# A hybrid encoder layer on one core: the recurrence's queries and decay inputs are transposed raw, the sigmoids follow, and attention scores go map by map

## The chip, the core and the metric

The kernel runs on one core of a Trainium2 chip. The metric is the device time of one execution in microseconds (us). TensorE (PE) multiplies and transposes, ScalarE (ACT) applies functions, VectorE (DVE) and GpSimd (POOL) do elementwise work, SyncE (SP) issues most transfers. Each engine has its own queue and works through it in order; between engines only semaphores count.

## The reference, cut to what matters

One layer, for a prompt of 2048 frames and a sample of 64 frames that follow 128 cached ones. Width 1024; four attention heads and four recurrence heads of 128.

```python
xn = rmsnorm(x) * norm_g
qa, ka, va, za, qr, fr, ir, zr = split(xn @ w_in)           # 8 groups of 4 heads x 128

# differential attention, a head has two maps of 64 columns
p_m = softmax(q_m @ k_m.T / 8 + alibi_bias, masked by blocks of 64)
oa  = (p_0 - lam * p_1) @ va

# gated linear recurrence, a head has a state of 128 x 128
log_f = logaddexp(log(lb), log1p(-lb) + log_sigmoid(fr))
key   = (1 - lb) * sigmoid(-fr)
q     = silu(qr)
o_t   = sum over s <= t of (q_t * exp(cum_t - cum_s)) . key_s * ir_s  +  (q_t * exp(cum_t)) @ state
state = exp(cum_last) * state + sum over s of (key_s * exp(cum_last - cum_s)) ir_s

x + concat(rmsnorm(oa) * silu(za), rmsnorm(o) * silu(zr)) @ w_out, then a last rmsnorm
```

`cum` is the running sum of `log_f` in a tile. Keys, values and the last states are outputs too.

## The kernel before, in words

For each of 4 heads the kernel goes over 17 tiles of 128 rows: `t` = 0 to 15 are the prompt, `t` = 16 (`SAMPLE`) the 64 sample frames. Every engine runs its own written-out order for a tile; there is no planner. What one pass over `t` does for the tile is overlapped with what is still to do for the tile before it.

**TensorE, stage (h, t).** `project` (L571) makes 512 columns of half B (`b` = 1, the recurrence's query, forget, input and gate columns) and then 512 of half A (`b` = 0, attention), each over eight `kt` with three products of split float32 (a high part and a low part). Between these matmuls stand, for the tile before: the attention scores `qk` (L691), a *unit* for each chunk `c` of up to 512 keys and each map `m`, from `kt` = `after` of half B on, one a `kt`; in half A at `kt` 2 `rec_scores` (L594, L598, L602), the recurrence's score products; at `kt` 6 the three transposes of the recurrence (L662 to L664). Then `attend` follows: transposes of the combined weights of a chunk (L632), `rec_output` (L611 to L614), transposes of the tile's own queries and keys (L670, L671), products with the values (L641). A tile has one chunk up to `t` = 3 and in the sample, two from `t` = 4, three from 8, four from 12.

**ScalarE.** `recurrence_columns` (L861 to L868): exponential of the negated query and forget columns, exponential of the forget column, `Ln(1 + .)`, exponential: three sigmoids in `rc`; then the value copy, and, behind a wait for GpSimd's `gates`, a copy and an exponential of the gate columns. `softmax_exp` of the tile before, both maps (L921). `copy_decayed_keys` (L830). `copy_recurrence` (L893 to L895) reads the transposed bank `tb`: `lf`, `qt`, `kt_`. Then `attention_columns` (L845 and on) with copies of the turned weights (L882) between, `copy_qk` (L901, L911), `sum_squares`, `decay_exp` (L930), the gates' sigmoids. In the last tile the next head's weights are rounded between these (`split_weights`, L812).

**VectorE.** `recurrence_columns` (L1138 floor, L1139 query times its sigmoid, into `nb`), `sum_scores` of the tile before (L1100, L1107), `combine` (L1196, L1197, and L1199, a chunk at a time: first map minus lambda times second), `accumulate_decay` (the running sum, L1159), `split_qk` (L1117, L1127), `biased_scores` of the tile (L1176 adds the bias and takes the maximum, unit by unit; L1186 negates it), with `finish` (L1147 to L1154) and `apply_decay` (L1205, L1206: the five levels, the decayed keys `kl`) between units.

**GpSimd.** `exponents` (13 subtractions of the running sum, L1408 to L1414), `head_scales`, `apply_decay` of the queries (L1382, L1387), `gates` (L1377, L1378), scaling and splitting of weights (L1339, L1333).

`need(engine, h, name, n)` waits for a semaphore's count. Two banks each of `qkb` and `tb` are used in turn, and `qk_free` and `t_evac` count their releases.

Of the kernel before, what the change touches and what calls it, by code (L numbers as in the profile page):

```python
# [25 lines left out]
P = 128  # L26
D_MODEL = 1024
SEQ = 2048
DEC = 64
PAST = 128  # L30
HEADS = 4
# [12 lines left out]
NX = NS + 2  # L44
HP = P // 2
# [69 lines left out]
def build(nc, x_turned, norm_turned, x_prompt, x_sample, cache_k, cache_v, state_h, w_in, lambda_qk, subln_g, rec_lb,  # L115
# [5 lines left out]
    with ctx:  # L121
# [28 lines left out]
        nb = sb("nb", [P, P])  # L150
# [3 lines left out]
        kt_ = sb("kt_", [P, P])  # L154
# [26 lines left out]
        def raw_piece(weights, b, kt):  # L181
# [49 lines left out]
            pb_free=NT, z_ready=NT, gates=NT, rect_t=NT, qk_t=NT + 1, q_split=NT,  # L231
            t_evac=T_USES, qk_done=2 * NCH, kscore_done=2 * NT, qk_free=QK_USES, neg_max=NT, prob_ready=NT,
            combined=NCH, at_t=NCH, pv_done=NT, cum_ready=NT, dist_ready=NT, decay_ready=NT, k_decayed=NT,
# [4 lines left out]
        PRIME = dict(a_evac=1, pb_free=1, fin_done=1, qk_free=2, t_evac=2, gates=1,  # L238
# [4 lines left out]
                         vector=("a_evac", "pb_free", "fin_done", "qk_free", "fo_add"),  # L243
# [33 lines left out]
        for t in range(NT):  # L277
# [7 lines left out]
            for c in range(len(chunks_of(t))):  # L285
                for m in range(2):
                    qk_use["qk", t, c, m] = len(qk_use)
                    qk_index[t, c, m] = len(qk_index)
                at_index[t, c] = len(at_index)
# [24 lines left out]
        def _(sp):  # L314
# [181 lines left out]
            need(sp, HEADS - 1, "neg_max", NT)  # L496
# [38 lines left out]
        def _(pe):  # L535
# [5 lines left out]
            def project(h, t, first):  # L541
# [5 lines left out]
                after = 2 if len(units) > 2 else 4  # L547
# [7 lines left out]
                for b, kt in steps:  # L555
                    if kt == 0:
                        need(pe, h, ("a_evac", "pb_free")[b], t)
                    if b == 0 and kt == 6:
                        transpose_recurrence(h, t, first)
# [118 lines left out]
            def qk_units(t):  # L678
                return [(c, m) for c in range(len(chunks_of(t))) for m in range(2)]
# [24 lines left out]
            def first_transposes(part):  # L704

                if part == 0:
                    pe.wait_ge(S["mixin0"], 16)
                    need(pe, HEADS - 1, "pb_free", NT)
# [70 lines left out]
        def _(act):  # L779
# [75 lines left out]
            def recurrence_columns(h, t):  # L855
# [4 lines left out]
                scale, minus = xrs[:, t:t + 1], nrs[:, t:t + 1]  # L860
                F(fb[:, 0:2, :].rearrange("p g c -> p (g c)"), pb[:, 0:2 * P], ACT.Exp, scale=minus)  # L861
                link(h, F(fb[:, 2, :], pb[:, P:2 * P], ACT.Exp, scale=scale))
# [610 lines left out]
```

## Time and profile before

| | us |
|---|---|
| median of 3 runs | 1533.54 |
| the runs | 1533.01 to 1533.68 |
| profiled execution | 1533.85 |
| its span in the trace | 1532.1 |
| TensorE busy | 1478.3 |
| ScalarE busy | 966.7 |
| VectorE busy | 876.6 |
| GpSimd busy | 765.7 |

The span runs from the first to the last instruction in the trace; the profiled execution's time has 1.75 us around it. The mean granted clock of TensorE is 0.992 of full speed. Busy time is a sum over stages: an engine can be idle much of the time and still be waited for in each stage, so the waits and the timeline are read beside it.

### The profile page before, as it was taken

What the parts mean: (1) busy time and instruction counts of PE and PEld (TensorE: products, weight loads), DVE (VectorE), ACT (ScalarE), POOL (GpSimd) and SP (SyncE); (2) the same over time, 40 slices, a digit from 0 to 9 for tenths busy, and PEclk for the clock granted to TensorE, in tenths of its full rate; (3) what the DMA queues carried; (4) which work ended last, traced back from release to release, by engine and by line L of the source; (5) the groups of instructions that cost most, each with busy time, mean ns of one, the idle gap of its engine ahead of it and who ended that gap; (6) DMA issues with size and microseconds to landing.
All of it is one profiled execution on the core that took longest, in us unless ns stands there. A gap on an engine that the chain in (4) does not pass through costs nothing.

```text
span 1532.1 us, 26281 instructions
## 1 busy us (share of the span) xinstructions
PE 1478.3 (96%) x8156; PEld 1250.0 (82%) x8156; DVE 876.6 (57%) x2469; ACT 966.7 (63%) x2602; POOL 765.7 (50%) x1819
## 2 busy tenths in 40 slices
PE   5999999999999999999999999999999999899997
PEld 4788888878888888878888888778888888788886
DVE  5466666675555666575555666754555566632332
ACT  6777777787666666786666666866666767511111
POOL 7655665556545655575546655665554335400000
PEclk9999999999999999999999999999999999999999
DMA  8554333252442212114422212124322221244332
GB/s 263 162 166 155 124 125 114 73 145 74 144 141 71 71 67 70 43 66 145 128 86 70 69 67 69 65 65 141 128 70 69 70 68 40 82 143 146 123 123 68
DMA packets 100288, 157.31 MB, mean 103 GB/s; under 512 B 8576, under 2 KB 78592, under 8 KB 91456
## 3 DMA queue, kind: packets, MB, share of 16 engines
q1 hardware_dynamic: 100160, 155.75, 31.1%
q8 instruction: 62, 1.02, 0.3%
q14 instruction: 66, 0.54, 0.1%
HBM read 111.16 MB, written 44.56 MB: 102 GB/s over the span
## 4 chain that ended last, share of the span: by engine, by line
PE 82%; DVE 8%; ACT 3%; issue 3%; POOL 2%; SPq 1%; DMA 1%; DVEq 0%; POOLq 0%; ACTq 0%
PE pab L571 38%; PE qkb L691 8%; PE oar L641 8%; PE qkb L755 6%; PE pab L755 6%; PE qkb L598 4%; PE tb L632 4%; DVE scores L1176 2%; DVE masked L1107 1%; DVE kq L1206 1%; PE qkb L594 1%; PE oar L614 1%; PE tb L742 1%; PE oar L611 1%; PE oar L613 1%
## 5 line engine op out<-in xcount | busy, mean ns | idle before, releaser
L571 PE MATMUL pab<-w_hi,xr 128*128 128x512 f32 x2176 | 783.6, 403 | 10.1 <-DVE w_lo L1037 8.5
L571 PEld LDWEIGHTS pab<-w_hi,xr 128*128 128x128 f32 x2176 | 412.7, 190 | 90.4 <-issue 8.5
L571 PE MATMUL pab<-w_lo,xr 128*128 128x512 f32 x1088 | 427.2, 393 | 0.0
L1408 POOL TENSOR_TENSOR dd<-dd 128x64 f32<-128x64 f32 x340 | 103.9, 306 | 366.6 <-DVE dd L1159 366.3
L571 PEld LDWEIGHTS pab<-w_lo,xr 128*128 128x128 f32 x1088 | 207.0, 190 | 33.5
L1127 DVE TENSOR_TENSOR q<-tb,q 64x128 fp32r<-64x128 f32 x136 | 39.3, 289 | 287.9 <-ACT kp L901 287.0
L691 PE MATMUL qkb<-kp,q 128*128 128x512 f32 (+3 forms) x656 | 186.0, 365 | 8.1 <-DVE mxs L1176 6.4
L921 ACT ACTIVATE scores<-scores,nmx 128x128 f32<-128x128 f32 (+16 forms) x136 | 156.6, 1160 | 17.4 <-DVE nmx L1186 17.4
L691 PEld LDWEIGHTS qkb<-kp,q 128*128 128x128 f32 x656 | 118.5, 188 | 48.7 <-issue 16.3
L861 ACT ACTIVATE fb<-pab,nrs 128x256 f32<-128x256 f32 x68 | 32.3, 475 | 198.7 <-PE pab L571 198.6
L641 PE MATMUL oar<-vv,at 128*128 128x128 f32 x1104 | 152.4, 277 | 0.0
L641 PEld LDWEIGHTS oar<-vv,at 128*128 128x128 f32 x1104 | 136.4, 192 | 2.7 <-ACT at L882 0.9
L1176 DVE CUSTOM_DVE_ANT_0 scores<-qkb,bias,mxs 128x512 f32<-128x512 f32 (+2 forms) x192 | 121.4, 646 | 12.4 <-DVE mxs L1176 5.5
L1176 DVE CUSTOM_DVE_ANT_0 scores<-qkb,bias 128x512 f32<-128x512 f32 (+4 forms) x136 | 84.8, 625 | 73.2 <-PE qkb L691 73.0
L1409 POOL TENSOR_TENSOR dd<-dd 128x64 f32<-128x64 f32 x340 | 104.1, 306 | 0.0
L1387 POOL TENSOR_TENSOR kq<-qt,xx 128x64 f32<-128x64 f32 x340 | 103.5, 339 | 0.0
L882 ACT ACTIVATE at<-tb 128x512 f32<-128x512 f32 (+3 forms) x164 | 87.6, 534 | 23.4 <-PE tb L632 23.2
L1199 DVE SCALAR_TENSOR_TENSOR scores<-scores,cneg 128x512 f32<-128x512 f32 (+4 forms) x164 | 100.6, 662 | 2.4
L1107 DVE TENSOR_TENSOR masked<-masked 128x64 f32<-128x64 f32 x340 | 89.0, 262 | 11.7
L911 ACT ACTIVATE q<-tb 64x128 fp32r<-64x128 f32 x272 | 73.8, 271 | 28.3 <-PE tb L671 25.7
L1319 POOL TENSOR_SCALAR tms<-tsq 128x1 f32<-128x1 f32 x17 | 3.2, 191 | 175.2 <-ACT bias L988 90.2
L1206 DVE TENSOR_TENSOR kq<-kt_,xx 128x896 f32<-128x896 f32 x68 | 88.2, 1296 | 0.0
(161 smaller groups left out, 2834.3 us busy)
## 6 DMA issues: line engine op xcount, KB each, us to landing
xr<-xs SPq DMA_DIRECT2D x51, 1024.0 KB, 5.2
xs<-xr SPq DMA_DIRECT2D x17, 1024.0 KB, 5.0
w_raw<-in_w_in SPq DMA_DIRECT2D x48, 256.0 KB, 6.1
w_raw<-in_x_turned SPq DMA_DIRECT2D x17, 512.0 KB, 4.9
mix<-mx SPq DMA_DIRECT2D x68, 128.0 KB, 2.2
xr<-mix SPq DMA_DIRECT2D x17, 512.0 KB, 5.4
w_raw<-in_x_prompt SPq DMA_DIRECT2D x16, 512.0 KB, 4.2
scores<-in_x_prompt SPq DMA_DIRECT2D x16, 512.0 KB, 4.8
```

Of the source, the lines that this page charges most:

```text
L571: last = mm(pab[:, b, :], x, w[:, kt, 512 * b:512 * b + 512], start=(kt == 0 and part == 0 and w is w_hi), stop=(kt == KT - 1 and part == 1))
L641: last = mm(oar[:, 0, 0:VD], at[0:n, u % 2, b:b + P], vv[0:n, slot, :], start=(c == 0 and j == 0), stop=(c == len(chunks) - 1 and j == len ...
L691: last = mm(qkb[:, u % 2, 0:w], q2[:, m, part, :], kp[:, m, k0:k0 + w], start=(part == 0), stop=(part == 1))
L755: last = mm(bank[:, b, :], x, w[:, kt, 512 * b:512 * b + 512], start=(kt == 0 and part == 0 and w is w_hi), stop=(kt == KT - 1 and part == 1))
L921: last = F(scores[:, m, 0:n], scores[:, m, 0:n], ACT.Exp, bias=nmx[:, m:m + 1], scale=SCALE, accum_out=sums[:, m:m + 1])
L1107: summed = tt(late, late, level, ALU.add)
L1176: v.tensor_tensor_reduce(out=scores[:, m, off:off + w], in0=qkb[:, u % 2, 0:w], in1=bias[:, zero + off:zero + off + w], scale=1.0, scalar= ...
L1199: stt(scores[:, 0, off:off + w], scores[:, 1, off:off + w], cneg[:, 0:1], scores[:, 0, off:off + w], ALU.mult, ALU.add).then_inc(S["combin ...
L1206: tt(kl[:, :, :], kt_[:, :].unsqueeze(1).to_broadcast([P, NS, P]), xx[:, 0:NS, :], ALU.mult).then_inc(S["k_decayed"], 1)
L1387: last = g.tensor_tensor(ql[:, late:late + HP].rearrange("p (b r) -> p b r", r=s), *halves, ALU.mult)
L1408: g.tensor_tensor(o[:, :, 0, :], ref, c[:, :, 0, :], sub)
L1409: g.tensor_tensor(o[:, :, 1, :], c[:, :, 1, :], ref, sub)
```

## The change

- ScalarE copies the recurrence's raw query and forget columns, scaled by the row's norm, to `rq`, and the value and gate columns directly behind. TensorE transposes these two (not three) tiles, at `kt` 2 of half A, ahead of `rec_scores`.
- A new `recurrence_sigmoids` on ScalarE makes the sigmoids from the transposed bank. VectorE's `recurrence_columns` waits for them, sets the floor and makes `qt` from the bank. `log_decay` on ScalarE takes the logarithm behind the floor; `qt` and `kt_` are no longer copied, and `kl` is made with the sigmoid and the scale `lbh` in one instruction.
- Score units go map by map, with a maximum and a semaphore for each map; `softmax_exp` of the first map of the tile before stands ahead of `recurrence_columns`, the second map behind the sigmoids.
- Each chunk's unit waits for the unit ahead of it. `apply_decay` stands ahead of the units in tiles of one chunk. `after` is 4 for two units, 3 for four and six, else 2.
- Five of GpSimd's 13 subtractions (the two widest levels and the first row) go to VectorE, behind the running sum.
- The pieces of the next head's weights in the last tile are put in other places of ScalarE's order.

```diff
@@ PE project
-                after = 2 if len(units) > 2 else 4
+                after = {2: 4, 4: 3, 6: 3}.get(len(units), 2)
-                    if b == 0 and kt == 6:
+                    if b == 0 and kt == 2:
                         transpose_recurrence(h, t, first)
...
-                need(pe, h, "pb_free", t + 1)
-                tr(tb[:, u % 2, 0:P], nb[:, :], ident[:, :])
-                tr(tb[:, u % 2, P:2 * P], rc[:, 1, :], ident[:, :])
-                tr(tb[:, u % 2, 2 * P:3 * P], rc[:, 2, :], ident[:, :]).then_inc(S["rect_t"], 1)
+                need(pe, h, "rec_nat", t + 1)
+                for j in range(2):
+                    last = tr(tb[:, u % 2, P * j:P * j + P], rq[:, j, :], ident[:, :])
+                last.then_inc(S["rect_t"], 1)
...
-                return [(c, m) for c in range(len(chunks_of(t))) for m in range(2)]
+                return [(c, m) for m in range(2) for c in range(len(chunks_of(t)))]
@@ ACT
+                F(rq[:, :, :].rearrange("p g c -> p (g c)"), pb[:, 0:2 * P], ACT.Copy, scale=xrs[:, t:t + 1]).then_inc(S["rec_nat"], 1)
+                F(vr[:, slot3(t), :], pb[:, 2 * P:3 * P], ACT.Copy, scale=xrs[:, t:t + 1])
+                need(act, h, "gates", t)
+                F(zz[:, 1, :], pb[:, 3 * P:4 * P], ACT.Copy, scale=xrs[:, t:t + 1])
+                F(ez[:, 1, :], pb[:, 3 * P:4 * P], ACT.Exp, scale=nrs[:, t:t + 1]).then_inc(S["b_evac"], 1)
+
+            def recurrence_sigmoids(h, t):
+                u = rec_use(h, t)
+                need(act, h, "rect_t", t + 1)
+                F(fb[:, 0:2, :].rearrange("p g c -> p (g c)"), tb[:, u % 2, 0:2 * P], ACT.Exp, scale=-1.0)
+                link(h, F(fb[:, 2, :], tb[:, u % 2, P:2 * P], ACT.Exp))
                 link(h, F(fb[:, :, :], fb[:, :, :], ACT.Ln, bias=1.0))
...
+                F(rc[:, :, :], fb[:, :, :], ACT.Exp, scale=-1.0).then_inc(S["rec_sig"], 1)
...
+            def log_decay(h, t):
+                need(act, h, "rec_floor", t + 1)
+                F(lf[:, :], rc[:, 1, :], ACT.Ln, scale=lbh[:, 1:2], bias=lbh[:, 0:1]).then_inc(S["log_f"], 1)
...
-                        split_weights(h, 1, range(6))
+                        split_weights(h, 1, range(5))
+                    if before:
+                        softmax_exp(*before, 0)
+                    if t == SAMPLE:
+                        split_weights(h, 1, (5,))
                     recurrence_columns(h, t)
-                    if t == SAMPLE:
-                        split_weights(h, 1, (6, 7))
+                    recurrence_sigmoids(h, t)
                     if before:
-                        softmax_exp(*before)
+                        softmax_exp(*before, 1)
...
-                    copy_recurrence(h, t)
+                    log_decay(h, t)
                     if t == SAMPLE:
+                        split_weights(h, 1, (6, 7))
                         split_weights(h, 0, (0, 1))
@@ DVE
-                need(dve, h, "b_evac", t + 1)
...
-                ts(rc[:, 1, :], rc[:, 1, :], FMIN, None, ALU.max)
-                stt(nb[:, :], pab[:, 1, 0:P], xrs[:, t:t + 1], rc[:, 0, :], ALU.mult, ALU.mult).then_inc(S["pb_free"], 1)
+                need(dve, h, "rec_sig", t + 1)
+                ts(rc[:, 1, :], rc[:, 1, :], FMIN, None, ALU.max).then_inc(S["rec_floor"], 1)
...
+                tt(qt[:, :], tb[:, rec_use(h, t) % 2, 0:P], rc[:, 0, :], ALU.mult).then_inc(S["t_evac"], 1)
...
+                for j in WIDE:
...
+                    tt(o[:, :, 0, :], ref, c[:, :, 0, :], ALU.subtract)
+                    tt(o[:, :, 1, :], c[:, :, 1, :], ref, ALU.subtract)
+                tt(dd[:, 0, 0:n], cum[:, n - 1:n].to_broadcast([P, n]), cum[:, 0:n], ALU.subtract
+                   ).then_inc(S["dist_wide"], 1)
...
-                if t == SAMPLE:
+                if len(chunks) == 1:
                     apply_decay(h, t)
...
+                for i, (m, c) in enumerate((m, c) for m in range(2) for c in range(len(chunks))):
...
+                    if c > 0:
+                        need(dve, h, "qk_free", u)
...
+                    if c == len(chunks) - 1:
+                        need(dve, h, "qk_free", u + 1)
+                        ts(nmx[:, m:m + 1], mxs[:, m, c:c + 1], -SCALE, None, ALU.mult).then_inc(S["neg_max"], 1)
+                    if i == 1 and len(chunks) > 1:
                         finish(*before)
-                    if c == 1:
+                    if i == 3:
                         apply_decay(h, t)
...
-                need(dve, h, "prob_ready", t + 1)
+                need(dve, h, "prob_ready", 2 * t + 2)
...
-                tt(kl[:, :, :], kt_[:, :].unsqueeze(1).to_broadcast([P, NS, P]), xx[:, 0:NS, :], ALU.mult
-                   ).then_inc(S["k_decayed"], 1)
+                stt(kl[:, :, :], rc[:, 2, :].unsqueeze(1).to_broadcast([P, NS, P]), lbh[:, 1:2], xx[:, 0:NS, :], ALU.mult,
+                    ALU.mult).then_inc(S["k_decayed"], 1)
```

## Rows read from the trace of the kernel before

**Rows 1.** The profile page, part 1: busy time (share of the span) of each engine.
```profile
PE 1478.3 (96%) x8156; PEld 1250.0 (82%) x8156; DVE 876.6 (57%) x2469; ACT 966.7 (63%) x2602; POOL 765.7 (50%) x1819
```

**Rows 2.** TensorE's waits: total us, times, longest.
```profile
PE qkb L691 <- DVE mxs L1176: 6.4, 15, 1.0
...
PE tb L632 <- DVE scores L1199: 6.1, 7, 1.5
PE qkb L594 <- DVE kq L1206: 5.3, 15, 0.7
```

**Rows 3.** Timeline, all engines, head 1, `t` = 12: start us, us, instruction [idle before].
```profile
565.39 0.40 PE L571 MATMUL pab<-w_hi,xr 128*128 128x512 f32 x1
...
565.62 0.38 PE L594 MATMUL qkb<-kq 128*128 128x128 f32 x2
...
566.50 1.58 ACT L921 ACTIVATE scores<-scores,nmx 128x1536 f32<-128x1536 f32 x1
...
569.79 0.27 PE L662 MATMUL tb<-ident,nb 128*128 128x128 f32 x1
...
570.01 0.27 PE L664 MATMUL tb<-ident,rc 128*128 128x128 f32 x1
...
570.22 2.08 DVE L1199 SCALAR_TENSOR_TENSOR scores<-scores,cneg 128x512 f32<-128x512 f32 x3
570.32 0.46 ACT L893 ACTIVATE lf<-tb,lbh 128x128 f32<-128x128 f32 x1 [0.43 <-PE tb L664]
...
571.51 1.03 PE L632 MATMUL tb<-ident,scores 128*128 128x128 f32 x8
```

**Rows 4.** ScalarE's timeline, head 1, `t` = 4.
```profile
416.99 0.47 ACT L861 ACTIVATE fb<-pab,nrs 128x256 f32<-128x256 f32 x1 [2.55 <-PE pab L571]
417.36 0.36 ACT L862 ACTIVATE fb<-pab,xrs 128x128 f32<-128x128 f32 x1
417.75 0.53 ACT L863 ACTIVATE fb<-fb 128x384 f32<-128x384 f32 x1
418.31 0.52 ACT L864 ACTIVATE rc<-fb 128x384 f32<-128x384 f32 x1
```

**Rows 5.** VectorE's timeline, head 1, `t` = 4.
```profile
417.62 1.08 DVE L1206 TENSOR_TENSOR kq<-kt_,xx 128x896 f32<-128x896 f32 x1
419.64 0.23 DVE L1138 TENSOR_SCALAR rc<-rc 128x128 f32<-128x128 f32 x1 [0.94 <-ACT ez L868]
...
421.28 0.75 DVE L1107 TENSOR_TENSOR masked<-masked 128x64 f32<-128x64 f32 x3
421.94 0.16 DVE L1196 RECIPROCAL rsum<-sums 128x2 f32<-128x2 f32 x1
...
422.39 0.75 DVE L1199 SCALAR_TENSOR_TENSOR scores<-scores,cneg 128x512 f32<-128x512 f32 x1
```

**Rows 6.** Timeline, head 1, `t` = 8: the decayed keys of the tile before.
```profile
486.43 1.52 DVE L1206 TENSOR_TENSOR kq<-kt_,xx 128x896 f32<-128x896 f32 x1
```

**Rows 7.** Timeline, head 1, `t` = 0.
```profile
357.38 0.37 ACT L867 ACTIVATE zz<-pab,xrs 128x128 f32<-128x128 f32 x1 [1.88 <-POOL gate L1378]
...
361.35 0.41 PE L632 MATMUL tb<-ident,scores 128*128 128x128 f32 x2 [0.18 <-DVE scores L1199]
```

**Rows 8.** Groups by line: busy us, mean ns of one, idle before and releaser.
```profile
L1408 POOL TENSOR_TENSOR dd<-dd 128x64 f32<-128x64 f32 x340 | 103.9, 306 | 366.6 <-DVE dd L1159 366.3
...
L1127 DVE TENSOR_TENSOR q<-tb,q 64x128 fp32r<-64x128 f32 x136 | 39.3, 289 | 287.9 <-ACT kp L901 287.0
```

**Rows 9.** Timeline, head 0, `t` = 1: GpSimd's level products and TensorE.
```profile
41.93 3.25 POOL L1387 TENSOR_TENSOR kq<-qt,xx 128x64 f32<-128x64 f32 x5
...
45.29 0.77 PE L594 MATMUL qkb<-kq 128*128 128x128 f32 x2 [3.08 <-issue]
```

**Rows 10.** Windows: us, busy PE, PEld, DVE, ACT, POOL (instructions), granted clock, DMA share, GB/s.
```profile
45.00:50.00 5.00, 4.71 (x18) 4.36 (x19) 2.42 (x11) 2.59 (x9) 2.29 (x5) 0.50 0.53 213
```

**Rows 11.** VectorE's timeline, head 1, `t` = 16.
```profile
659.54 2.47 DVE L1107 TENSOR_TENSOR masked<-masked 128x64 f32<-128x64 f32 x3
```

More of the change, by code:

```diff
@@ L44 @@
 NX = NS + 2
+WIDE = (0, 1)
 HP = P // 2
@@ L915, in copy_qk, with softmax_exp @@
                     high_keys(t_use["cache", t], 0, CACHE_SLOT * P)
-            def softmax_exp(h, t):
+            def softmax_exp(h, t, m):
                 n = keys_of(t)[1]
-                need(act, h, "neg_max", t + 1)
-                for m in range(2):
-                    last = F(scores[:, m, 0:n], scores[:, m, 0:n], ACT.Exp, bias=nmx[:, m:m + 1], scale=SCALE,
-                             accum_out=sums[:, m:m + 1])
-                last.then_inc(S["prob_ready"], 1)
+                need(act, h, "neg_max", 2 * t + m + 1)
+                F(scores[:, m, 0:n], scores[:, m, 0:n], ACT.Exp, bias=nmx[:, m:m + 1], scale=SCALE,
+                  accum_out=sums[:, m:m + 1]).then_inc(S["prob_ready"], 1)
             def decay_exp(h, t):
                 need(act, h, "dist_ready", t + 1)
+                need(act, h, "dist_wide", t + 1)
                 if t > 0 or not (isinstance(h, int) and h == 0):
@@ L994, in _ @@
                 head(h, False)
-            softmax_exp(HEADS - 1, SAMPLE)
+            for m in range(2):
+                softmax_exp(HEADS - 1, SAMPLE, m)
             epi_hi(0, 1)
@@ L1162, in biased_scores @@
+                tt(dd[:, 0, 0:n], cum[:, n - 1:n].to_broadcast([P, n]), cum[:, 0:n], ALU.subtract
+                   ).then_inc(S["dist_wide"], 1)
             def biased_scores(h, t, before):
                 chunks = chunks_of(t)
-                if t == SAMPLE:
+                if len(chunks) == 1:
                     apply_decay(h, t)
                 zero = SEQ - P - P * (t if t < PT else 1)
-                for c, (_, w, off) in enumerate(chunks):
-                    for m in range(2):
-                        u = qk_use["qk", t, c, m]
-                        need(dve, h, "qk_done", qk_index[t, c, m] + 1)
-                        if c > 0:
-                            need(dve, h, "qk_free", u - 1)
-                        apart(dve)
-                        v.tensor_tensor_reduce(
-                            out=scores[:, m, off:off + w], in0=qkb[:, u % 2, 0:w],
-                            in1=bias[:, zero + off:zero + off + w], scale=1.0,
-                            scalar=(mxs[:, m, c - 1:c] if c else -3e38), op0=ALU.add, op1=ALU.max,
-                            accum_out=mxs[:, m, c:c + 1]).then_inc(S["qk_free"], 1)
-                    if c == 0 and len(chunks) > 1:
@@ new lines, in biased_scores @@
+                for i, (m, c) in enumerate((m, c) for m in range(2) for c in range(len(chunks))):
+                    _, w, off = chunks[c]
+                    u = qk_use["qk", t, c, m]
+                    need(dve, h, "qk_done", qk_index[t, c, m] + 1)
+                    if c > 0:
+                        need(dve, h, "qk_free", u)
+                    apart(dve)
+                    v.tensor_tensor_reduce(
+                        out=scores[:, m, off:off + w], in0=qkb[:, u % 2, 0:w],
+                        in1=bias[:, zero + off:zero + off + w], scale=1.0,
+                        scalar=(mxs[:, m, c - 1:c] if c else -3e38), op0=ALU.add, op1=ALU.max,
+                        accum_out=mxs[:, m, c:c + 1]).then_inc(S["qk_free"], 1)
+                    if c == len(chunks) - 1:
+                        need(dve, h, "qk_free", u + 1)
+                        ts(nmx[:, m:m + 1], mxs[:, m, c:c + 1], -SCALE, None, ALU.mult).then_inc(S["neg_max"], 1)
+                    if i == 1 and len(chunks) > 1:
@@ L1398, in exponents @@
             def exponents(h, t):
-                n = P if t < PT else DEC
                 need(pool, h, "cum_ready", t + 1)
```

64 lines of the change are left out of this document (28 added, 36 removed).

## The prediction

> **What bounds the kernel now.** I read the summary of busy time first: TensorE is busy in 96% of the span, no other engine in more than 63% [rows 1]. So time can only come out of TensorE's own work (here: 68 transposes of one tile) or out of the gaps between its instructions, and new work on another engine costs nothing as long as TensorE does not come to wait for it. Next the list of what TensorE waits for [rows 2]. Three lines bear on this change: 6.4 us before score products (L691, for a buffer that VectorE frees), 6.1 us before the transposes of the combined weights (L632, for VectorE's `combine`), 5.3 us before the recurrence's score products (L594, for `kl`, VectorE's L1206). Then the timelines, to see in which stages these fall and how narrow the margins are elsewhere. I call a stage the work on one tile `t` of a head, and count time from its first L594.
>
> A stage with a long history: L594 at 565.62, the three transposes at 569.79, the first combined block's transposes at 571.51 [rows 3]. TensorE never waits there, but VectorE's combine begins at 570.22, 0.75 us for one block and 2.08 for three [rows 3, 5]: its first block is ready about 0.5 us before TensorE wants it. That margin is what the change spends.
>
> **The change part by part.** *Fewer transposes.* The transposes start 0.11 us apart, 569.79 to 570.01 for two steps [rows 3]. One of three goes in 68 stages: 7.5 us, if nothing else fills the place.
>
> *The turned chain.* Before, VectorE could multiply the level scores (`sum_scores`) as soon as the floor was set, long before the transposes. Now its queue opens with the wait for the sigmoids of the transposed tile, and `sum_scores` and `combine` stand behind that wait, and TensorE's L632 and the level sums that L611 reads wait for them. From the first transpose (time 0, now at `kt` 2): the second starts at 0.11; ScalarE's first reading of the bank came 0.31 after the last transpose's start (570.01 to 570.32 [rows 3]), so at 0.42. The four sigmoid instructions were 0.37, 0.39, 0.56 and 0.52 us apart from the one to the next or in length [rows 4]; the first two lose their pointer operand, and of two instructions of the same size the one with two pointers (L893, scale and bias) takes 0.46 where the one with one (L862, scale) takes 0.36 [rows 3, 4]; I take 0.09 off each: 1.66 in all, done at 2.08. Floor and `sum_scores` took from 419.64 to 421.94, with the old L1139 where the new query product stands: 2.30, to 4.38. Reciprocal and `cneg` 0.45 (421.94 to 422.39), first block 0.75 [rows 5], a semaphore's 0.1: ready at 5.68. The second map's exponential, 1.58 us [rows 3], ends at some 3.9 and does not bind. TensorE used to be at L632 5.89 after L594 (565.62 to 571.51 [rows 3]); without one transpose it is there at 5.78. The first block is 0.10 early. The second follows 0.67 later ((2.08 − 0.75)/2 [rows 3, 5]) at 6.35, while four transposes take TensorE from 5.78 to 6.22: a wait of about 0.13, for which I take 0.2, as two more engines hand over on this path. So from `t` = 8 the transpose saved is lost again: +0.09 in 32 stages is +2.9; in the 12 stages of `t` = 5 to 7 it is mostly kept, −0.08, −1.0. Together **+2**. The bounds: −4.8 (44 × 0.11, no wait) and +10 (pointer prices, below).
>
> The Trainium skill ("ScalarE: Activation LUTs", section "What ACT_TABLE_LOAD costs") gives an ACTIVATE with immediate operands 186 ns plus 0.833 per element, some 93 ns for each pointer operand, and the same 93 as overlap; by it the first exponential would be 0.40 us long, where the row with a pointer has 0.47, and the sum would move by less than 0.05 a stage.
>
> *Short stages.* In the 16 stages of `t` = 1 to 4 TensorE waited at L594 in nearly all (15 waits [rows 2]; the `kl` that began at 417.62 took to 418.70 [rows 5]). Now `apply_decay` stands ahead of the score units there, and two transposes ahead of L594. I let the whole 5.3 go, and the third transpose's 16 × 0.11 = 1.8, since combine is one block: **−7.1**. Bound above: −1.8.
>
> *Two-chunk stages.* The score units are now given out one `kt` later (four units, `after` 3 for 2), and `apply_decay` still stands behind the fourth. Its three matmuls of 0.23 (565.39 to 565.62 [rows 3]) are 0.7; the maximum's own scaling and the wait of each unit on the one ahead add 0.3. At its latest `kl` ended at 487.95 (486.43 + 1.52 [rows 6]), just as TensorE came; 1 us later, less the two transposes' 0.22, is a wait of up to 0.75; where `kl` takes 1.08 [rows 5] it is 0.3. I take 0.65 a head: **+2.6**, from 0 to 8.
>
> *Trailing units.* Of the 6.4 us before L691 [rows 2] I give back **1.7**: with the short last chunk of the first map in fourth place VectorE is less behind at the end of the row. Bounds 0 and 6.4.
>
> *The first tile of heads 1 to 3.* There ScalarE waits for GpSimd's gates (1.88, `zz` at 357.38 [rows 7]), and the sigmoids were ahead of that wait. Now they stand behind it: `zz` and `ez` at 0.27 each (0.37 less the 0.10 by which such instructions overlap, 416.99 + 0.47 against 417.36 [rows 4]) to 357.92, sigmoids 1.66, floor and sums 2.30, 0.45, and one short block 0.5: 362.8. TensorE came to L632 at 361.35 [rows 7]. A new wait of 1.5 in three heads: **+4.6**. Lower bound 0, if the gates come sooner.
>
> *The last tile.* VectorE's sums run there beside GpSimd's `w_lo` and take 2.47 us for three instructions that elsewhere take 0.75 [rows 5, 11]; this makes the 1.5 us waits at L632. They now start later, which costs up to 1.1, but two of the weight pieces come after `log_decay`, so that GpSimd pauses, which gives up to 1.2. I take −0.3 a head: **−1.2**, from −4.8 to +4.4.
>
> *Subtractions.* GpSimd loses five of thirteen at 0.306 us, VectorE gets them in 287.9 us of idle time before it splits the queries [rows 8], 4.2 us a stage: nothing, except at the **start**. There TensorE stood for 3.08 us before L594, with GpSimd's products the last to come, at 45.18 (41.93 + 3.25 [rows 9]), and for the next 5 us the granted clock was 0.50, the lower level [rows 10]. GpSimd ends 1.5 us sooner; of the half clock, which costs half of 5 us, I count 1.0: **−2.5**, from 0 to −6.
>
> The raw copies and the first map's exponential ahead of them lie in ScalarE's wait for the columns (2.55 us at 416.99 [rows 4]). If it were late by more than the distance to `kt` 2, the transposes would wait too.
>
> **Sum:** −7.1 + 2 + 2.6 − 1.7 + 4.6 − 1.2 − 2.5 = −3.3. The profiled execution took 1533.85 (span 1532.1), 0.3 over the median of 1533.54. The sum against it gives 1530.55, and as a median 1530.2. A measurement of this kernel can tell about 0.2%, 3.1 us, from no change: the forecast stands just at that edge. Its own range is 1526 to 1535.
>
> **Rivals.** *A, slower: VectorE's queue.* Mechanism: everything behind the sigmoid wait. Price: if the sigmoids cost what they do with pointers, or one more hand-over is paid, by 0.18 a stage, the first block comes at 5.86, after TensorE, and each of 44 stages pays 0.18: +7.9, 1538. It decides from 0.15 a stage on. For it: a margin of only 0.10. Against: TensorE's wait at L594 in some stages gives the chain time.
>
> *B, TensorE alone counts.* All transposes are kept (−7.5), the L594 waits and the idle at the start go (−8.9), trailing units −1.7, with no new wait: −18, 1515. For it: 96% busy. Against: the gates row [rows 7] and the second block.
>
> *C, no net change.* The start stays: VectorE's added subtractions and GpSimd's run side by side and slow each other, as in the last tile [rows 11], so that the products come no sooner and the low clock stays: the sum is then −0.8 and the time 1532.7. The Trainium skill ("GPSIMD Engine Reference", section "8. Key points") says that GpSimd shares its SBUF interfaces with VectorE and contends with instructions that have two SBUF inputs; 2.47 against 0.75 agrees, and the subtractions are of that kind, which would make it 1532.7.
>
> **How the numbers follow.** The forecast 0.35, A 0.25, B (or most of the way to it) 0.20, C 0.20. Faster by over 0.2%: 0.6 of the forecast's share, all but a little of B, a little of C: 0.46. Within 0.2%: the rest of the forecast, most of C, a little of A: 0.31. Slower: 0.23. The range runs from short of B, 1518, to A with the start not improved, 1541.
>
> **What would show it.** Right: no L594 wait in `t` = 1 to 4; L632 waiting for VectorE by 0.1 to 0.2 from `t` = 8 on, mostly before its second block; a 1.5 us wait at L632 in the first stage of heads 1 to 3; L594 at the start some 1.5 us sooner. Wrong: sigmoids much shorter or longer than 1.66; the first block late in every stage (A); no L632 waits at all (B); transposes that wait for the raw copy, which would mean that the first map's exponential is late, and which I give no price.

## The result, and the profile after

The changed kernel takes 1552.65 us (median of 4 runs, 1551.53 to 1554.89) against 1533.28 for the kernel before in the same comparison: ratio 1.0132, 95% interval 1.0118 to 1.0146. It is slower by 19.4 us where I forecast 3 faster, and above my whole range. The profiled execution took 1552.52, its span is 1550.8.

The page's busy time of each engine, to be read beside [rows 1]:

```profile
PE 1475.3 (95%) x8088; PEld 1244.9 (80%) x8088; DVE 964.0 (62%) x2877; ACT 957.5 (62%) x2534; POOL 672.8 (43%) x1479
```

TensorE has 68 instructions fewer and 3 us less work; what came is idle time. Its waits, beside [rows 2] (source lines are shifted: L633 is the old L632, L595 the old L594, L692 the old L691; L664 holds the recurrence's transposes):

```profile
PE tb L633 <- DVE scores L1218: 25.7, 21, 2.5
PE tb L664 <- ACT rq L861: 10.6, 5, 8.6
PE qkb L692 <- DVE mxs L1196: 10.5, 27, 0.9
...
PE qkb L595 <- DVE kq L1225: 3.0, 9, 0.5
```

The wait for the combined weights went from 6.1 to 25.7, for the scores' bank from 6.4 to 10.5; the keys' wait (L595) fell from 5.3 to 3.0, and none of the 3.0 is in tiles 1 to 4, where the 5.3 were; all of it is new, in tiles 6 to 8. Of L664's 10.6 the 8.6 stand at the very start, where the old transposes waited 6.3.

Where this happened is seen by taking, in both traces, the time from the start of one tile's query transposes (L670, after: L671) to that of the next tile, and adding the differences over the four heads. A row so holds the score units of the tile before: those of tile 15 are in the row of tile 16. The column to the right is what the terms of the prediction that fall there add to.

| tiles | after − before, us | predicted |
|---|---|---|
| 0 (heads 1 to 3) | +4.6 | +4.6 |
| 1 (with the start) | −6.5 | −9.6 with 2 to 4 |
| 2 to 4 | +1.4 | |
| 5 to 12 | +2.0 | |
| 13 to 15 | +5.8 | +2.9 with 5 to 12 |
| 16 | +10.8 | −1.2 |

The table sums to 18.1; the start before the first of these transposes adds 0.7. So the last tile alone is over half of it, tiles 13 to 15 are another third, and the short tiles gave far less than they should. One number depends on the execution: of tile 1's −6.5, head 0 has −4.1, and there the low clock of [rows 10] did not come (1.00 from 45 to 51 us). In the profiled executions of two kernels below that are the same up to there (the weight pieces put earlier; GpSimd waits for the combine) it came (0.50 or 0.51), and that tile is 3.5 us longer than here.

**The short tiles.** ScalarE's timeline in tile 2 of head 1:

```profile
389.12 0.47 ACT L861 ACTIVATE rq<-pab,xrs 128x256 f32<-128x256 f32 x1
389.49 0.36 ACT L862 ACTIVATE vr<-pab,xrs 128x128 f32<-128x128 f32 x1
391.56 0.37 ACT L864 ACTIVATE zz<-pab,xrs 128x128 f32<-128x128 f32 x1 [1.70 <-POOL gate L1397]
391.82 0.36 ACT L865 ACTIVATE ez<-pab,nrs 128x128 f32<-128x128 f32 x1
392.07 0.38 ACT L870 ACTIVATE fb<-tb 128x256 f32<-128x256 f32 x1
```

and TensorE's in the same tile:

```profile
390.29 0.38 PE L664 MATMUL tb<-ident,rq 128*128 128x128 f32 x2
...
397.09 0.41 PE L633 MATMUL tb<-ident,scores 128*128 128x128 f32 x2 [0.91 <-DVE scores L1218]
```

The transposes started at 390.29, so the sigmoids could have begun some 0.4 later; they began at 392.07, because the gate columns ahead of them in ScalarE's queue waited 1.70 for GpSimd. This is the wait of [rows 7], in a tile where I had not counted it. Before the change, in the same tile, the sigmoids stood ahead of the gate columns, and these came to the head of the queue just as GpSimd's gates ended, at 387.37. ScalarE:

```profile
387.40 0.37 ACT L867 ACTIVATE zz<-pab,xrs 128x128 f32<-128x128 f32 x1
```

and GpSimd:

```profile
385.91 1.46 POOL L1378 TENSOR_TENSOR gate<-zz,gains 128x256 f32<-128x256 f32 x1
```

**The last tile.** VectorE's timeline in tile 16 of head 1:

```profile
664.10 1.17 DVE L1144 TENSOR_SCALAR rc<-rc 128x128 f32<-128x128 f32 x1 [1.44 <-ACT rc L875]
...
666.62 0.75 DVE L1115 TENSOR_TENSOR masked<-masked 128x64 f32<-128x64 f32 x3
...
667.48 1.05 DVE L1216 SCALAR_TENSOR_TENSOR cneg<-sums,rsum,lam 128x1 f32<-128x1 f32 x1
668.56 3.71 DVE L1218 SCALAR_TENSOR_TENSOR scores<-scores,cneg 128x512 f32<-128x512 f32 x4
```

GpSimd's in the same stretch (`w_lo` are the low parts of the next head's weights, one for each piece that ScalarE has rounded):

```profile
661.39 3.79 POOL L1352 TENSOR_TENSOR w_lo<-w_raw,w_hi 128x512 fp32r<-128x512 f32 x3
667.20 2.53 POOL L1352 TENSOR_TENSOR w_lo<-w_raw,w_hi 128x512 fp32r<-128x512 f32 x2 [2.02 <-ACT w_hi L813]
```

and TensorE's:

```profile
670.43 1.75 PE L633 MATMUL tb<-ident,scores 128*128 128x128 f32 x8 [2.54 <-DVE scores L1218]
```

The level sums are quick now, 0.75 for three where [rows 11] has 2.47: GpSimd paused, as I forecast. But its pause ends at 667.20, and the two last low parts (about 1.3 us each) fall on the reciprocal's product (1.05 us for one column, 0.22 at other times) and on the first block of the combine; another lies on the floor (1.17 for 0.23). Then the clock (windows of the engines' busy time; the granted clock is the third number from the end):

```profile
668.00:671.00 3.00, 0.57 (x4) 0.45 (x4) 2.96 (x4) 1.19 (x4) 1.73 (x2) 0.96 0.00 0
671.00:674.00 3.00, 3.00 (x16) 2.94 (x15) 2.97 (x7) 2.65 (x7) 0.12 (x1) 0.50 0.01 3
```

After the 2.54 us without work TensorE ran for three us at the lower of its two levels, so the wait is paid more than once.

### The profile page after: what moved, and what is told of

The parts are those of the page before. It is cut to its first block and busy times, and to the rows that moved or that the text cites. A ratio compares the mean times of both kernels' runs of the same rounds, so it can differ in the third digit from the quotient of the medians.

```text
span 1550.8 us, 26263 instructions
## 1 busy us (share of the span) xinstructions
PE 1475.3 (95%) x8088; PEld 1244.9 (80%) x8088; DVE 964.0 (62%) x2877; ACT 957.5 (62%) x2534; POOL 672.8 (43%) x1479
## 5 line engine op out<-in xcount | busy, mean ns | idle before, releaser
L572 PE MATMUL pab<-w_hi,xr 128*128 128x512 f32 x2176 | 764.2, 399 | 10.1 <-DVE w_lo L1045 8.5
L1428 POOL TENSOR_TENSOR dd<-dd 128x64 f32<-128x64 f32 x204 | 64.6, 317 | 384.6 <-DVE dd L1167 384.5
L692 PE MATMUL qkb<-kp,q 128*128 128x512 f32 (+2 forms) x656 | 185.6, 364 | 11.2 <-DVE mxs L1196 10.5
L692 PEld LDWEIGHTS qkb<-kp,q 128*128 128x128 f32 x656 | 119.0, 188 | 52.1 <-issue 13.4
L1196 DVE CUSTOM_DVE_ANT_0 scores<-qkb,bias,mxs 128x512 f32<-128x512 f32 (+3 forms) x192 | 124.6, 649 | 38.1 <-PE qkb L692 19.7
L633 PE MATMUL tb<-ident,scores 128*128 128x128 f32 x552 | 85.0, 279 | 26.2 <-DVE scores L1218 25.7
L1218 DVE SCALAR_TENSOR_TENSOR scores<-scores,cneg 128x512 f32<-128x512 f32 (+4 forms) x164 | 105.6, 692 | 2.4
L633 PEld LDWEIGHTS tb<-ident,scores 128*128 128x128 f32 x552 | 64.0, 143 | 46.0 <-issue 41.4
L1413 POOL TENSOR_SCALAR ms<-ssq 128x2 f32<-128x2 f32 x68 | 13.0, 192 | 196.9 <-ACT junk L895 196.9
L846 ACT ACTIVATE qn<-pab,xrs 128x128 f32<-128x128 f32 x68 | 24.9, 366 | 115.6 <-PE pab L572 115.6
L1144 DVE TENSOR_SCALAR rc<-rc 128x128 f32<-128x128 f32 x68 | 19.1, 281 | 119.5 <-ACT rc L875 119.3
L915 ACT ACTIVATE q<-tb 64x128 fp32r<-64x128 f32 x272 | 73.7, 271 | 28.3 <-PE tb L672 25.7
```

The lines of the kernel that those rows point to most:

```text
L572: last = mm(pab[:, b, :], x, w[:, kt, 512 * b:512 * b + 512], start=(kt == 0 and part == 0 and w is w_hi), stop=(kt == KT - 1 and part == 1))
L633: last = tr(tb[0:n, u % 2, b:b + P], scores[:, 0, chunks[c][2] + b:chunks[c][2] + b + n], ident[:, :])
L692: last = mm(qkb[:, u % 2, 0:w], q2[:, m, part, :], kp[:, m, k0:k0 + w], start=(part == 0), stop=(part == 1))
L915: F(q2[HD * place:HD * place + HD, m, 0, :], tb[rows, u % 2, 0:P], ACT.Copy)
L1196: v.tensor_tensor_reduce(out=scores[:, m, off:off + w], in0=qkb[:, u % 2, 0:w], in1=bias[:, zero + off:zero + off + w], scale=1.0, scalar= ...
L1218: stt(scores[:, 0, off:off + w], scores[:, 1, off:off + w], cneg[:, 0:1], scores[:, 0, off:off + w], ALU.mult, ALU.add).then_inc(S["combin ...
```

## The experiments

Each kernel is the changed one with the edits shown, unless it says otherwise. All ratios are against the kernel before, run on the same chip beside them; its median lay between 1531.4 and 1532.9. Where a text says by how much two kernels differ in a tile, it is by the tile table, made for them.

**Sigmoids ahead of the gate columns.**

```diff
@@ ACT head: the gate columns are a function of their own
                     recurrence_columns(h, t)
+                    if t > 4:
+                        gate_columns(h, t)
                     recurrence_sigmoids(h, t)
+                    if t <= 4:
+                        gate_columns(h, t)
```

> The changed kernel, but in tiles 0 to 4 the sigmoids of the transposed tile stand ahead of the gate columns (copy and exponential that wait for GpSimd's gates) on ScalarE. Theory G: in these tiles the sigmoids are late because they are queued behind that wait; then TensorE's waits before L633 in tiles 0 to 4 (4.7 us a head, 18.7 in all) nearly vanish and the time falls by 13 to 18, to 1535 to 1540. Rival D, the turned chain is too long by itself (my case A): the waits stay at two thirds or more, and the time falls by 5 at most, to 1548 or more.

Measured: 1534.86, ratio 1.0015 (1.0004 to 1.0027), 17.8 us less than the changed kernel. ScalarE in tile 2, head 1, and TensorE's wait over the execution:

```profile
382.82 0.38 ACT L873 ACTIVATE fb<-tb 128x256 f32<-128x256 f32 x1 [0.85 <-PE tb L664]
...
384.39 0.35 ACT L867 ACTIVATE zz<-pab,xrs 128x128 f32<-128x128 f32 x1
```

```profile
PE tb L633 <- DVE scores L1225: 9.9, 5, 2.5
```

The sigmoids now wait for the transposes alone, the gate copy behind them for nothing, and 15.8 of the 25.7 us are gone; by the tile table, 15.7 us come out of tiles 0 to 4 (5.4 of them out of tile 0). Theory G holds; the chain by itself (my case A) is not what costs there. The profiled execution is also 3.1 shorter in tile 16, where nothing was edited; this is the clock (last section).

**The weight pieces put earlier in the last tile.**

```diff
-                        split_weights(h, 1, range(5))
+                        split_weights(h, 1, range(7))
...
-                        split_weights(h, 1, (5,))
+                        split_weights(h, 1, (7,))
...
-                        split_weights(h, 1, (6, 7))
```

> The changed kernel, but in the last tile pieces 5 and 6 of the next head's weights are rounded ahead of the first map's exponential and piece 7 right behind it, none behind the decay's logarithm. Theory P: GpSimd's last two pieces run beside VectorE's combine there and slow it (0.8 for the reciprocal's product, 1.0 for the first block); without that TensorE's wait at L633 of 2.5 falls to about 0.7, four times: 7 us less, 1545. Rival D, the wait is the length of the turned chain, and the pieces only slow the level sums instead: 0 to 2 us less, 1550 to 1552.

Measured: 1554.34, ratio 1.0121 (1.0091 to 1.0150): no gain. VectorE in tile 16 of head 1:

```profile
666.54 1.13 DVE L1143 TENSOR_SCALAR rc<-rc 128x128 f32<-128x128 f32 x1 [1.46 <-ACT rc L875]
...
667.79 0.41 DVE L1107 TENSOR_TENSOR masked<-qkb,causal 128x256 f32<-128x256 f32 x1
668.24 1.95 DVE L1114 TENSOR_TENSOR masked<-masked 128x64 f32<-128x64 f32 x2
...
671.34 0.22 DVE L1215 SCALAR_TENSOR_TENSOR cneg<-sums,rsum,lam 128x1 f32<-128x1 f32 x1
```

and GpSimd:

```profile
659.24 10.86 POOL L1351 TENSOR_TENSOR w_lo<-w_raw,w_hi 128x512 fp32r<-128x512 f32 x8
```

The product is at 0.22 again, but two level sums take 1.95 (0.49 after the change): GpSimd's eight low parts, now without a pause, lie on the floor and the sums instead. The wait at L633 there fell only from 2.5 to 2.2. This forecast of theory P was wrong in its size; it left open whether contention or length is behind the wait, since the edit moved the contention and did not take it away.

**GpSimd waits for the combine.**

```diff
@@ POOL head, last tile
-                        split_weights(h, 1, range(KT))
+                        split_weights(h, 1, range(5))
+                        need(pool, h, "combined", at_index[t - 1, len(chunks_of(t - 1)) - 1] + 1)
+                        split_weights(h, 1, range(5, KT))
```

> The changed kernel with one edit: in the last tile GpSimd makes five of the eight low parts of the next head's weights at once and waits for the end of VectorE's combine before the other three. Theory P: what makes TensorE wait 2.5 at L633 there is GpSimd's work beside VectorE's floor (1.2 for 0.2) and combine (1.0 for 0.2, 1.7 for 0.75), so the wait falls below 0.5 and with it the low clock that follows it (1.6 more): 9 to 16 us less, 1537 to 1544. Rival D, the turned chain is too long there even undisturbed: the wait stays at 1.5 or more, 0 to 5 us less.

Measured: 1541.52, ratio 1.0059 (1.0043 to 1.0076), 11 us less. VectorE in tile 16 of head 1, and TensorE's waits:

```profile
663.55 0.23 DVE L1144 TENSOR_SCALAR rc<-rc 128x128 f32<-128x128 f32 x1 [1.44 <-ACT rc L875]
...
665.99 0.22 DVE L1216 SCALAR_TENSOR_TENSOR cneg<-sums,rsum,lam 128x1 f32<-128x1 f32 x1
666.24 2.74 DVE L1218 SCALAR_TENSOR_TENSOR scores<-scores,cneg 128x512 f32<-128x512 f32 x4
```

```profile
PE tb L633 <- DVE scores L1218: 10.7, 14, 1.9
...
PE pab L731 <- DVE kp L1125: 4.8, 1, 4.8
...
PE qkb L692 <- issue: 2.6, 3, 0.9
```

and the clock behind it (third number from the end):

```profile
669.00:672.00 3.00, 2.92 (x26) 2.72 (x25) 2.97 (x5) 3.00 (x9) 2.94 (x2) 1.00 0.06 14
```

With no GpSimd work beside it the same chain is in time: tile 16 takes 14.9 us less over the four heads, and 15 us of the L633 wait go, 9.9 of them in tile 16. The low clock behind that wait goes too: after the change it lasted some 3.4 us in each head, which at half speed is 1.7, so some 6.8 of the 14.9. Theory P holds, and the length of the turned chain is not the cause. Some is given back: 1.8 at L731 after the last head, and new waits at L692 in tile 0, where VectorE's split of the queries and keys now comes late.

**The score units' place.**

```diff
-                after = {2: 4, 4: 3, 6: 3}.get(len(units), 2)
+                after = {2: 4, 6: 3}.get(len(units), 2)
```

> The changed kernel with after = 2 for four units, as before the change. Theory K: TensorE's waits at L595 in tiles 6 to 8 (1.6 us a head) come from the fourth unit and so the decayed keys being one kt later; they vanish, 4 to 6 us less, 1547 to 1549. Rival S, the keys are late because each unit waits for the unit ahead and for two maxima: the waits stay at half or more, 0 to 3 us less.

Measured: 1548.48, ratio 1.0094 (1.0074 to 1.0113), 4.2 less. The waits of L595 for the keys, 3.0 us, are gone from the list, and tiles 6 to 8 are 2.9 shorter. Theory K holds; that the rest of the 4.2 is the edit's is not shown.

**The keys behind the third unit.**

```diff
-                    if i == 3:
+                    if i == (2 if len(chunks) == 4 else 3):
                         apply_decay(h, t)
```

> The changed kernel, but in tiles of four chunks VectorE makes the decayed keys behind the third score unit instead of the fourth. Theory L: the waits at L692 in tiles 13 to 15 (3.8 us a head) come from the 1.57 us of the decayed keys standing between the short fourth unit and four full ones; they fall by 0.3 to 0.5 a tile, 4 to 6 us less. Rival S, they come from each unit's wait for the unit ahead (0.17 each): 0 to 1 us less, and the first map's exponential, now later, could cost a wait before the transposes.

Measured: 1544.18, ratio 1.0070 (1.0046 to 1.0094), 8.5 less. What was in the way is in the changed kernel's VectorE timeline, tile 14 of head 1 (the fourth unit, the keys, the fifth unit):

```profile
609.91 0.48 DVE L1196 CUSTOM_DVE_ANT_0 scores<-qkb,bias,mxs 128x256 f32<-128x256 f32 x1 [0.18 <-issue]
...
610.57 1.57 DVE L1225 SCALAR_TENSOR_TENSOR kq<-rc,lbh,xx 128x896 f32<-128x896 f32 x1
612.06 0.68 DVE L1196 CUSTOM_DVE_ANT_0 scores<-qkb,bias 128x512 f32<-128x512 f32 x1
```

and TensorE's wait with the keys earlier:

```profile
PE qkb L692 <- DVE mxs L1196: 2.5, 8, 0.8
```

10.5 became 2.5. In the old order four full units stood ahead of the keys, and two full and two short ones behind; map by map the short one of the first map comes fourth, and three full ones and a short one stand behind the keys. Theory L holds. The 8.5 are above my 4 to 6, but not all of it is the keys': tiles 13 to 15 are 3.7 shorter and tile 16 5.1, and in tile 16 two heads ran at full clock that had the lower level after the change, some 1.7 each. Without that the table gives 5.4.

**Four edits together**, the ones above but the weight pieces.

> The changed kernel with four edits: sigmoids ahead of the gate columns in tiles 0 to 4, after = 2 for four units, decayed keys behind the third unit in tiles of four chunks, and GpSimd's wait for the combine in the last tile. If the four causes are separate, their gains add: 18 + 4 + 8 + 9 or more from 1552.7, so 1514 or less; if the gains of the separate runs share the clock, 1516 to 1522. Rival: a wait hidden behind those removed comes up (the transposes for the raw copy, L664; L595 for the keys), 1524 or more.

Measured: 1522.93, ratio 0.9939 (0.9923 to 0.9956). Added up the four gains are 41.6; together they give 29.7. TensorE's waits show where a part of the rest went:

```profile
PE tb L664 <- ACT rq L861: 11.9, 5, 8.0
...
PE pab L731 <- DVE kp L1132: 4.8, 1, 4.8
PE qkb L692 <- issue: 3.9, 3, 1.4
```

In tile 0 of heads 1 to 3, where every queue is behind the last tile's weights, L692 waits 1.3 for the split of the queries and keys and L664 1.05 for the raw copy. Against the changed kernel these three lines give back 7.0 of the 11.9. Another part was counted more than once: in the profiled executions of three of the single edits (the sigmoids, `after`, the keys) two heads had the full clock in tile 16, some 3 us, which the edit of GpSimd gives in all four. The time is just above my second case, 1516 to 1522. Tile 0 is still 1.9 us a head longer than before the change.

**The subtractions given back to GpSimd**, on top of the four edits.

```diff
-WIDE = (0, 1)
+WIDE = ()
```

> As the kernel with the four edits, but the subtractions of the two widest levels are GpSimd's again (12 of 13 there). Theory of the prediction: they are hidden either way but at the start, where GpSimd's products come 1 us later: 0 to 3 us slower. Rival: VectorE's share costs it at L633 or L692 in some tiles, so that giving it back makes the kernel 1 us or more faster.

Measured: 1532.25, ratio 1.0004 (0.9994 to 1.0013): 9 us slower than the four edits, well over my 3. TensorE in tile 0 of head 2:

```profile
676.37 0.41 PE L664 MATMUL tb<-ident,rq 128*128 128x128 f32 x2 [2.92 <-ACT rq L861]
...
679.04 0.63 PE L572 MATMUL pab<-w_lo,xr 128*128 128x512 f32 x1
679.47 1.05 PE L572 MATMUL pab<-w_hi,xr 128*128 128x512 f32 x2
```

The transposes wait 2.92 for the raw copy there, and the matmuls behind them start 0.43 apart (679.04 to 679.47), about half the speed (0.23 in [rows 3], 565.39 to 565.62). By the tile table 6.5 us come in tile 0 of heads 2 and 3 and another 5 in tiles 1, 3 and 4 of head 0, with 4 less elsewhere; from tile 5 to 15 next to nothing changes. Of the 6.5, some 5.1 are the low clock: 0.50 for some 3.4 us in head 2 and 6.8 in head 3, none of it in the kernel with the four edits. So the move of the subtractions is hidden in the long tiles, as I had counted it, and on top of the four edits worth far more than 1.5 where GpSimd is behind. What it is worth in the changed kernel itself is not shown.

**The first map's exponential behind the sigmoids**, on top of the four edits.

```diff
@@ ACT head
-                    if before:
-                        softmax_exp(*before, 0)
...
                     if before:
+                        softmax_exp(*before, 0)
                         softmax_exp(*before, 1)
```

> As the kernel with the four edits, but the first map's exponential stands behind the sigmoids with the second. If the turn needs it ahead, combine waits for 3 to 4 us of exponentials after the sigmoids: first block at 7.0 or later in tiles 12 to 16 where TensorE comes at 5.8, waits at L633 of 0.5 to 1.5 in 36 tiles, 20 to 45 us slower. Rival: TensorE is held up elsewhere in those tiles, 5 us slower at most.

Measured: 1550.35, ratio 1.0121 (1.0104 to 1.0137): 27 slower. TensorE's wait:

```profile
PE tb L633 <- DVE scores L1224: 21.9, 24, 1.5
```

24 waits of up to 1.5, all in tiles 11 to 16; with the four edits alone the line has 1.0 in 3. So the exponential ahead of the columns is worth 27 us here, nearly all that the four edits gain.

**The raw copy first in tile 0**, on top of the four edits.

```diff
-                    if before:
+                    if before and t > 0:
                         softmax_exp(*before, 0)
...
                     recurrence_columns(h, t)
+                    if before and t == 0:
+                        softmax_exp(*before, 0)
```

> The kernel with the four edits, and in tile 0 of heads 1 to 3 the raw copy stands ahead of the first map's exponential. Theory R: TensorE's wait of 1.05 before the transposes (L664) there is ScalarE standing in that exponential's wait for the maximum; it goes, 3 us less, 1520. Rival S: the keys and queries that L595 needs come just as late, the wait moves there, 0 to 1 us less.

Measured: 1523.63, ratio 0.9946 (0.9932 to 0.9960): no different from the four edits. L664's waits in heads 1 to 3 are gone, but tile 0 is shorter by 0.5 to 0.9 a head only, 2.0 in all: more than rival S's 1, less than theory R's 3. L595 has new waits of 0.3 in two heads, so only a part of the wait is seen to move there.

**Six pieces at once**, on top of the raw copy first.

```diff
-                        split_weights(h, 1, range(5))
+                        split_weights(h, 1, range(6))
...
-                        split_weights(h, 1, range(5, KT))
+                        split_weights(h, 1, range(6, KT))
```

> As the run before, but GpSimd makes six of the eight low parts at once in the last tile and two behind the combine. Theory Q: the three behind it push VectorE's split of the queries past TensorE's call for the scores in tile 0 (L692, 1.3 a head); with two the wait falls by about 0.8, while the sixth slows floor or level sums by up to 1.1 and gives back a wait at L633: between 2 us less and 3 us more than the run before. Rival: neither matters, within 1 us.

Measured: 1519.42, ratio 0.9914 (0.9900 to 0.9927), the fastest kernel of the study. Tile 0 loses another 1.0 in heads 2 and 3; L633 in the last tile waits 0.5 more on average. By the ratios that is some 0.3% or 4 to 5 us less than the run before, outside my range of 2 less to 3 more; the two traces show 2.4 less in tile 0 and 1.8 more in tile 16, so most of the gain is not traced.

**The kernel before, with the keys first in short tiles.**

```diff
@@ DVE biased_scores of the kernel before
-                if t == SAMPLE:
+                if len(chunks) == 1:
                     apply_decay(h, t)
...
-                    if t < SAMPLE:
-                        apply_decay(h, t)
```

> The kernel before, with one edit taken from the change: in tiles of one chunk VectorE makes the decayed keys ahead of the score units. If the 5.3 us before L594 in tiles 1 to 4 come from the keys' place in VectorE's queue and the turn is not needed for it, they go: 1526 to 1529. Rival: the units come later and the softmax behind them makes TensorE wait at L632 instead: 0 to 2 us less.

Measured: 1524.70, ratio 0.9950 (0.9936 to 0.9963). This is below my 1526 to 1529. One edit of a few lines gives what my sum had under short tiles: its tiles 1 to 4 are 9.9 us shorter than before, 7.5 of it in heads 1 to 3. Another 2.7 are in tile 1 of head 0, that of [rows 9]; there the low clock of [rows 10] came earlier, from 29 to 39 us, so they are not shown to be the edit's. Its list of TensorE's waits has no L594 for VectorE any more.

**The kernel before, with two edits**: that one, and GpSimd's wait for the combine with six pieces ahead of it.

```diff
-                        split_weights(h, 1, range(KT))
+                        split_weights(h, 1, range(6))
+                        need(pool, h, "combined", at_index[t - 1, len(chunks_of(t - 1)) - 1] + 1)
+                        split_weights(h, 1, range(6, KT))
```

> The kernel before with two edits: decayed keys ahead of the score units in tiles of one chunk, and in the last tile GpSimd makes six low parts at once and two behind VectorE's combine. If GpSimd's work beside the level sums is what makes TensorE wait 1.5 at L632 there, the wait falls to 0.6 or less (ScalarE's exponentials then end last), 3 to 5 us less than the run with the first edit alone, 1520 to 1522, as fast as the mended kernel with the turn (1519 to 1524), so that the turn itself gains nothing here. If the pieces behind the combine cost tile 0 as much as they save, or the wait is due to the exponentials, 1524 to 1527.

Measured: 1528.96, ratio 0.9980 (0.9969 to 0.9991): slower than with the first edit alone, and above both my ranges. The waits:

```profile
PE qkb L594 <- POOL kq L1385: 7.4, 3, 3.1
...
PE qkb L594 <- issue: 2.8, 2, 2.2
...
PE tb L632 <- DVE scores L1197: 1.4, 4, 0.4
```

L632's 5.8 fell to 1.4 as in the better case, but in tile 0 of heads 1 to 3 TensorE now stands for 2.1 to 2.2 before L594, for GpSimd's products (the 3.1 is that of the start; the list puts head 1's 2.2 down to issue, but GpSimd's products end 0.1 before it too), and two of these waits were followed by matmuls 0.43 apart: tile 16 is 3.6 shorter and tile 0 9.9 longer than with the first edit alone, some 5.1 of it the low clock. The gain moved into a worse wait. The forecast that both orders would end equal is not borne out: the mended kernel with the turn is at 0.9914, the old order with what I could add to it at 0.9950. They differ in more than the turn, so this says that the changed kernel can be made to pay, not how much of it is the turn. The mended kernel's trace against that of the old order with the first edit alone shows where: tiles 1 to 6 of heads 1 to 3 are 0.1 to 0.2 shorter each, about a transpose; tiles 8 to 12 are 0.4 longer in all, tiles 13 to 15 2.1 longer; tile 16 is 4.4 shorter. So the transpose saved is kept in short tiles and lost in long ones, much as the sum had it, and the largest gain of the mended kernel is in the last tile.

## Why the prediction was wrong

The step that failed most is the term for the last tile: −1.2, bounds −4.8 to +4.4; measured +10.8. I counted GpSimd's pause as time for the level sums and its end at no price, and took +1.1 a head as the most the later sums could cost. The runs show GpSimd's last pieces on the floor and on the combine, a wait of 2.5 a head, and a low clock behind it, some 1.7 a head, which I had no term for. With those pieces out of the way the term is −4.1 (10.8 − 14.9), near my lower bound.

The second is the short tiles: −7.1 and −2.5 for the start; measured −5.1 for tiles 1 to 4. The waits that I counted on did go. But the turned chain had a cost there that I put at nothing: I saw ScalarE's wait for the gates stand ahead of the sigmoids, but only in tile 0. In tiles 1 to 4 the same wait was there, covered by the sigmoids that then ran before it. Edited, those tiles are 10.3 us shorter than after the change, 15.4 shorter than before it. So the cost left out was 10.3, and that the row is only 4.5 off is partly luck: the gain itself was larger than my sum. The keys' place alone gives 7.5 in heads 1 to 3 of the old order, where the waits sum to some 4; why it gives more than the waits is not shown. The start's share is not settled either: its score products begin at 44.17 where they began at 45.29, 1.1 sooner and not 1.5, and the low clock that I priced came in some executions of equal code there and not in others.

The third is the trailing units: −1.7 predicted; tiles 13 to 15 are 5.8 longer. I valued the tail of the row and not the units around the decayed keys, which now stand ahead of full blocks: 3.7 of the 5.8 go with that edit. Some 1.8 are TensorE's new 0.2 a tile before the second combined block, of the size that I had forecast but only from tile 13 on, not from tile 8 (eight transposes take 1.27 in tile 14, shown below, and 1.03 in [rows 3]).

What held: tile 0 is +4.6 as predicted, with a wait of 1.6 at L633 in heads 1 to 3 where I had 1.5. That the sum agrees to a tenth is luck: beside it stand 0.4 to 0.6 a head at L664 for the raw copy, a wait that I named and gave no price. The sigmoids take 1.66 as summed, from 615.25 to 616.91 in ScalarE's timeline of tile 14, head 1:

```profile
615.25 0.38 ACT L870 ACTIVATE fb<-tb 128x256 f32<-128x256 f32 x1 [1.61 <-PE tb L664]
...
616.39 0.52 ACT L875 ACTIVATE rc<-fb 128x384 f32<-128x384 f32 x1
```

The first is 0.38 long, where the Trainium skill ("ScalarE: Activation LUTs", section "What ACT_TABLE_LOAD costs") gives 0.40 as an estimate from its figures: the trace agrees. TensorE goes from the transposes to the first combined block in 5.74, with 5.78 predicted:

```profile
614.83 0.39 PE L664 MATMUL tb<-ident,rq 128*128 128x128 f32 x2
...
620.57 1.27 PE L633 MATMUL tb<-ident,scores 128*128 128x128 f32 x8
```

So the long tiles 5 to 12, which I feared most, cost 2.0, less than the 2.9 that `after` = 2 takes out of tiles 6 to 8 again (my term for the two-chunk tiles was 2.6, with bounds to 8). Rival A came out on its side, slower, but not by its mechanism: no tile from 5 to 12 waits at L633 for more than about 0.1.

## What to carry to other kernels

When work is moved behind another instruction in a queue, look at every stage for waits of that instruction which the moved work used to cover: a wait that shows in one stage of the trace is hidden in others. When an engine that contends is made to pause, ask where its work goes next and price that place; and try the small edits of a large change one by one, since one of them may hold most of the gain.

## What the runs showed of the hardware

Two short VectorE instructions that began beside one of GpSimd's low parts of 1.3 us ended within 0.1 us of it, whatever their own size: 1.17 for a floor of 0.23 (ended at 665.27, the low part at 665.18), 1.05 for a product of one column of 0.22. Not all are held: with the weight pieces put earlier, L1107's product of 0.41 ran beside the low parts at its usual length, and it reads one of its two inputs from the matmul bank `qkb`. The Trainium skill ("GPSIMD Engine Reference", section "8. Key points") speaks of contention with two SBUF inputs; the product of one column has them and agrees, but the floor reads a single SBUF tile. The same section also names a mode of two ports, and no run here shows whether the floor was in it.

The same wait of TensorE was followed by the lower clock in some executions and not in others. With the sigmoids first, L633 waited 2.5 in the last tile of heads 0, 1 and 2 as in the changed kernel; in head 0 the clock stayed at 1.00 and the tile was 1.7 shorter than there, in head 1 it fell to 0.50:

```profile
338.00:341.00 3.00, 2.97 (x26) 2.76 (x26) 3.00 (x6) 2.46 (x7) 0.00 (x0) 1.00 0.00 0
661.50:664.50 3.00, 3.00 (x16) 3.00 (x15) 2.96 (x8) 2.78 (x7) 0.43 (x2) 0.50 0.01 3
```

At the start, 3.1 before L594 was followed by 0.50 in the kernel before [rows 10], and by 1.00 in the same 5 us of the kernel before with two edits, which waited 3.1 too. In tile 0 of head 1, a wait of 1.6 at L633 was followed by 1.00 after the change and by 0.50 for six us with `after` = 2. So tile 1 of head 0 differs by up to 4 us between kernels that are equal there, and differences of single kernels under some 4 us are read from the waits, not from the time.
